# Dilated attention: query layout and the score product of the unit-stride group

## The chip, the cores and the metric

The kernel runs on one core of one Trainium2 chip. The metric is the device time of one execution in microseconds (us): 2904.6 us as the median of 3 runs of the kernel before (2903.54 to 2905.06).

## The reference, cut to what matters

Three blocks follow each other on 1024 tokens of width 1024: a first block with gated linear attention, sparse attention and pooling, then a "fox" attention block, then a dilated attention block. Everything is float32. The change lies in the dilated block alone:

```python
DIL_PATTERN = ((128, 1), (512, 4), (2048, 16))     # (window, dilation) of each of 3 groups
proj = h @ w_in                                    # q, k, v of 3 groups x 8 heads x 128, and a gate z
for g, (window, dilation) in enumerate(DIL_PATTERN):
    # keys t, t-d, ..., t-window; bias = -slope * distance; softmax of 1/sqrt(128) * q.k + bias
    o, lse = dilated_window_attention(q[:, :, g], k[:, :, g], v[:, :, g], slopes[g], window, dilation)
wts = softmax(stack(lses))                         # the groups are joined by their denominators
o = sum(wts * outs)
return (o * silu(z)) @ w_out
```

A query tile of 128 tokens sees at most 256 keys in group 0 (distance up to 128, the unit stride), and in groups 1 and 2 only keys of its own class, token number modulo 4 (group 2, with stride 16, is masked further inside its class).

## The kernel before, in words

**Passes.** The dilated block runs in 8 passes, one for each head, and each pass handles that head in all 3 groups. For a pass, 13 units of [128 channels x 1024 tokens] are made beforehand: queries and keys of 3 groups, values of 3 groups (each made transposed, "T", and then turned by TensorE, "X"), and the gate. A T unit is a product with 1024 x 128 weights: in each half of 512 tokens, 8 blocks of the contraction times three fp32r products (high and low parts; `products`, lines 904 to 906), so 24 matmuls of 128 stationary columns and 512 moving columns in a half. An X half is four 128x128 transposes (line 944). ScalarE takes each half out of PSUM (`projected`, line 1846), and there it also lays out the tokens.

**Layouts.** The tokens of keys and transposed values of groups 1 and 2 lie class by class: token t goes to column 256 * (t mod 4) + t // 4. Keys of group 0 stay in plain order. Queries of all three groups lie class by class inside each tile of 128: token 128 i + 4 u + c goes to column 128 i + 32 c + u (lines 1838 to 1840).

**A step.** The attention of a pass has 8 steps, one for a tile of 128 queries. The rows of scores belong to the four classes, 32 rows each. `scores(s, 0)` makes the scores of groups 2 and 1 (line 1371): for each class one matmul with 32 stationary columns (the 32 queries of the class) that writes 32 partitions of PSUM, which is a strip of 32 columns of the TensorE array. `scores(s, 1)` makes those of group 0 (line 1380): one matmul with 128 stationary columns and up to 256 moving columns (the keys). Each piece ends with one semaphore increment, `sdone`. VectorE adds the bias (`sums`, line 2470) and finds the maximum (line 2480), ScalarE takes the exponential (line 1918), TensorE transposes the probabilities (`transposes`, line 1401), ScalarE takes them out of PSUM (line 1928), and TensorE multiplies them by the values (`values`, line 1423), again four matmuls of 32 stationary columns for each block of keys. `turn` transposes the output (line 1390), and VectorE applies the gate (line 2514).

**The order on TensorE.** It is written out by hand in `one`: in step t come the turn of step t-2, the transposes of step t, `scores(t + 1, 1)`, then a first share of the projection of the next pass (`project(p + 1, part1)`), in steps with more than two chunks the first values and transposes among it, then more projection, `scores(t + 2, 0)`, the rest of the projection and the values. The last pass has no next pass; in its steps 3 to 6 the first rows of the output product stand in the place of the projection (`out_rows`), and in its steps 0 to 2 nothing stands there. Before the steps of a pass, `scores(0, 0)`, `scores(0, 1)` and `scores(1, 0)` are made, in all passes but the first with an X half behind the second of them. The projection for the next pass is cut so that in step 5 of a pass the first unit after `scores(t + 1, 1)` is an X half, and in the others a T half.

**Records in the trace.** A float32 matmul leaves two records with a weight load each; an fp32r matmul and a transpose leave one. The 64 matmuls of line 1380 (8 passes of 8 steps) are 128 records.

Of the kernel before, what the change touches and what calls it, by code (L numbers as in the profile page):

```python
# [16 lines left out]
P = 128  # L17
# [17 lines left out]
DIL_CLASSES = 4  # L35
DIL_ROWS = P // DIL_CLASSES
DIL_SPAN = T // DIL_CLASSES
# [271 lines left out]
def build(nc, a):  # L309
    ctx = ExitStack()  # L310
    with ctx:
# [3 lines left out]
        def ps(name, shape):  # L315
            return ctx.enter_context(nc.psum_tensor(name, shape, F32))
# [27 lines left out]
        score = ps("score", [P, 2, 1024])  # L344
# [42 lines left out]
        def wait_pass(eng, s, p, per, local):  # L387

            if p * per + local <= 0:
                return  # L390
            eng.wait_ge(s, p * per + local)
# [74 lines left out]
        def projected(areas, groups):  # L466

            def take(n=T):
                return (areas[0] if areas[0].at + n <= areas[0].end else areas[1]).take(n)
            r = {"q": [take() for _ in range(groups)], "k": [take() for _ in range(groups)]}  # L470
            r["v"] = [take().rearrange("p (t c) -> p t c", c=P) for _ in range(groups)]
            r["g"] = take()
            return r
# [6 lines left out]
        def pair_area(area, rows):  # L480
# [22 lines left out]
        vT = [DL.take(T) for _ in range(2)]  # L503
# [5 lines left out]
                    dil=[projected([DH, DL], 3) for _ in range(2)])  # L509
# [391 lines left out]
        def _(pe):  # L901
# [435 lines left out]
            def attention(kind, base, first):  # L1337
# [20 lines left out]
                def one(p, turn_, follow):  # L1358
                    Q = sets[kind][turn_]

                    def scores(s, piece):
                        i, hh, segs, _ = steps[s]

                        wait_pass(pe, S["sread"], p, N * pieces, (s - 1) * pieces + piece + 1)
                        for g, buf, c0, j0, nb, _ in segs:
                            if buf != piece:
                                continue
                            if kind == "dil" and g > 0:
                                for u in range(DIL_CLASSES):
                                    part = slice(u * DIL_ROWS, (u + 1) * DIL_ROWS)  # L1370
                                    mm = pe.matmul(score[part, 0, c0:c0 + nb * P],  # L1371
                                                   Q["q"][g][:, i * P + u * DIL_ROWS:i * P + (u + 1) * DIL_ROWS],
                                                   Q["k"][g][:, u * DIL_SPAN:u * DIL_SPAN + nb * P], start=True, stop=True)
                                continue
                            rows = slice(0, P) if kind == "dil" else slice(64 * hh, 64 * hh + 64)
                            c, end = c0, c0 + nb * P
                            while c < end:
                                w = min(512 - c % 512, end - c)
                                k0 = j0 * P + c - c0
                                mm = pe.matmul(score[:, 0, c:c + w], Q["q"][g][rows, i * P:(i + 1) * P],  # L1380
                                               Q["k"][g][rows, k0:k0 + w], start=True, stop=True)
                                c += w
                        mm.then_inc(S["sdone"], 1)

                    def turn(s, p=p):
# [46 lines left out]
                    for piece in range(pieces):  # L1432
                        scores(0, piece)
                    if p > 0:

                        project(p, [(NB - 1, 0, None)])
                        turn(N - 2, p - 1)
                        turn(N - 1, p - 1)
                    scores(1, 0)
                    if p > 0:  # L1440
                        project(p, [(NB - 1, 1, None)])
                    for t in range(N):
# [5 lines left out]
                        if pieces == 2 and t + 1 < N:  # L1448
                            scores(t + 1, 1)
# [135 lines left out]
        def _(act):  # L1585
# [220 lines left out]
            def attention(kind, base, rows):  # L1806
# [17 lines left out]
                def projected(p, turn_, units):  # L1824
                    Q = sets[kind][turn_]
                    roles = DIL_ROLES if kind == "dil" else PAIR_ROLES
                    for b, half, _ in units:
                        act.wait_ge(pass_done[half], p * NB + (base + b + 1))
                        role, g = roles[b]
                        if role == "vT":  # L1830
                            dst = vT[g % 2] if kind == "dil" else R["vT"]
                        else:
                            dst = Q["g"] if role == "g" else Q[role][g]
                        if role == "v":
                            dst = dst.rearrange("p t c -> p (t c)")
                        alone = kind == "dsa" or p > 0
                        src = (obanks if not alone and b == (1 if kind == "dil" else 0) else proj)[half][:, :]
                        if role == "q" and kind == "dil":
                            dst = dst[:, half * 512:half * 512 + 512].rearrange("p (i c u) -> p i u c", c=DIL_CLASSES, u=DIL_ROWS)
                            src = src.rearrange("p (i u c) -> p i u c", c=DIL_CLASSES, u=DIL_ROWS)  # L1840
                        elif role in ("k", "vT") and g > 0:
                            dst = dst.rearrange("p (c u) -> p u c", c=DIL_CLASSES)[:, half * P:(half + 1) * P]
                            src = src.rearrange("p (u c) -> p u c", c=DIL_CLASSES)
                        else:
                            dst = dst[:, half * 512:half * 512 + 512]
                        act.activation(dst, src, ACT.Copy, scale=scale if role == "q" else 1.0).then_inc(pass_free[half], 1)  # L1846
# [8 lines left out]
                def pair(p, turn_, follow):  # L1855
# [27 lines left out]
                    if kind == "dsa" and p == 0:  # L1883
                        projected(2, 2, [(b, half, None) for b, half in PAIR_HALVES[2:4]])
# [7 lines left out]
                    for i in range(NT):  # L1892
                        head, first_part, second_part, tail = pair_units(kind, p, i)
                        turned(i, 0)
                        if follow:
                            projected(next_pair(kind, p), set_of(kind, next_pair(kind, p)), head)
                        elif kind == "dsa":
                            for t in RESIDUAL_TURNS[i][0:1]:
                                residual_turned(t)
                        turned(i, 1)  # L1900
                        if i + 1 < NT:
                            exp(i + 1)
                        if follow:
                            projected(next_pair(kind, p), set_of(kind, next_pair(kind, p)),
                                      units_done([first_part, second_part] + tail))
                        else:
                            if kind == "dsa":
                                for t in RESIDUAL_TURNS[i][1:]:
                                    residual_turned(t)
                            split_rows(m, i)  # L1910
# [854 lines left out]
```

## Time and profile before

| what | value |
|---|---|
| median of 3 runs | 2904.6 us |
| the profiled execution (its span, from the first to the last instruction; no other time of it is given) | 2902.8 us |
| TensorE matmuls busy | 2792.1 us, 96% of the span |
| VectorE, ScalarE, GpSimd busy | 1184.7, 902.8, 1022.5 us |
| mean granted TensorE clock | 0.980 of 2.4 GHz |
| the eight dilated passes | about 1690 to 2693 us of the span |

Busy time says how much of a stretch an engine had at least one instruction under way. Matmuls are pipelined: the time that one takes from the engine is the distance from its start to the start of the next, not its own duration. In the timeline, neighbouring instructions of one line and operation are merged into one row with their number ("x16").

### The profile page before, as it was taken

The page shows a single profiled execution, that of the slowest core. Times are in us where ns is not written, and L with a number is a line of the kernel's source. Part 1 is how long each engine was busy: PE and PEld are TensorE (multiplying, and loading weights), DVE is VectorE, ACT ScalarE, POOL GpSimd, SP SyncE. Part 2 cuts the span into 40 slices and gives each one's busy share as a digit, 9 for nine tenths or more (in the row PEclk, how much of TensorE's full clock was granted, in tenths as well). Part 3 has the DMA queues.
Part 4 walks back from the last instruction along what each step waited for, and adds up shares of the span by engine and source line. Part 5 has one row for each costly group of instructions (what it writes and reads, how often), then busy time and mean ns, then how long its engine had stood idle before and what let it go on. Part 6 is the DMA issues. An engine that isn't in the chain of part 4 may idle for free.

```text
span 2902.8 us, 41142 instructions
## 1 busy us (share of the span) xinstructions
PE 2792.1 (96%) x16908; PEld 2166.9 (75%) x16908; DVE 1184.7 (41%) x2813; ACT 902.8 (31%) x1701; POOL 1022.5 (35%) x447
## 2 busy tenths in 40 slices
PE   7999998899999999998999999999999999999998
PEld 5766675567777777776887878888888888887887
DVE  6989997556433333335335011111112121114323
ACT  5322413552333343344123122222222222224112
POOL 2542481133322222223632433333333333333531
PEclk8999998999999999999999999999999999999999
DMA  4110121121211111112121111111111111113211
GB/s 114 39 30 22 30 69 51 48 91 38 67 51 38 38 50 52 52 44 95 58 79 53 56 39 37 50 39 44 37 51 45 37 44 44 44 42 141 66 51 65
DMA packets 221334, 155.56 MB, mean 54 GB/s; under 512 B 25254, under 2 KB 207948, under 8 KB 221020
## 3 DMA queue, kind: packets, MB, share of 16 engines
q1 hardware_dynamic: 210076, 122.55, 14.6%
q10 hardware_dynamic: 11072, 30.39, 3.0%
q8 instruction: 134, 2.20, 0.3%
q14 instruction: 52, 0.43, 0.0%
HBM read 133.45 MB, written 19.47 MB: 53 GB/s over the span
## 4 chain that ended last, share of the span: by engine, by line
PE 51%; DVE 2%; issue 1%; ACT 1%; DMA 0%; ACTq 0%; DVEq 0%
PE proj L904 14%; PE proj L906 14%; PE proj L905 14%; PE out L1423 2%; PE score L1371 1%; PE score L1401 1%; PE score L1380 1%; PE proj L944 1%; PE out L905 0%; PE out L906 0%; PE out L904 0%; PE out L1390 0%; DMA y_scratch<-arena 0%; DVE arena L2343 0%; DVE arena L2470 0%
## 5 line engine op out<-in xcount | busy, mean ns | idle before, releaser
L904 PE MATMUL proj<-act_hi,w_hi 128*128 128x512 f32 x2560 | 1033.7, 404 | 10.4 <-ACT hT L1846 4.4
L906 PE MATMUL proj<-act_hi,w_lo 128*128 128x512 f32 x2560 | 1005.8, 393 | 0.0
L905 PE MATMUL proj<-act_lo,w_hi 128*128 128x512 f32 x2560 | 1005.3, 393 | 0.0
L777 POOL TENSOR_TENSOR w_hi<-w_raw,ones 128x1024 fp32r<-128x1024 f32 x175 | 420.6, 2403 | 1598.6 <-PE proj L906 1596.4
L904 PEld LDWEIGHTS proj<-act_hi,w_hi 128*128 128x128 f32 x2560 | 486.3, 190 | 122.8 <-issue 17.2
L906 PEld LDWEIGHTS proj<-act_hi,w_lo 128*128 128x128 f32 x2560 | 485.3, 190 | 104.7
L905 PEld LDWEIGHTS proj<-act_lo,w_hi 128*128 128x128 f32 x2560 | 486.6, 190 | 95.8 <-issue 0.2
L779 POOL TENSOR_TENSOR w_lo<-w_raw,w_hi 128x1024 fp32r<-128x1024 f32 x175 | 432.2, 2470 | 13.7
L1846 ACT ACTIVATE arena<-proj 128x512 f32<-128x512 f32 x236 | 175.9, 754 | 669.5 <-PE proj L906 645.5
L2470 DVE SCALAR_TENSOR_TENSOR arena<-arena,score 128x256 f32<-128x256 f32 (+1 forms) x192 | 76.1, 427 | 717.7 <-PE score L1371 676.9
L1872 ACT ACTIVATE arena<-score 128x512 f32<-128x512 f32 (+3 forms) x264 | 115.7, 486 | 197.9 <-PE score L1232 197.4
L2343 DVE CUSTOM_DVE_ANT_0 arena<-arena,score 128x512 f32<-128x512 f32 (+3 forms) x160 | 80.8, 542 | 215.3 <-PE score L1218 215.3
L2300 DVE MAX8 arena<-arena 128x8 f32<-128x640 f32 (+5 forms) x176 | 162.5, 924 | 5.3
L1862 ACT ACTIVATE arena<-arena 128x256 f32<-128x256 f32 (+7 forms) x176 | 135.2, 770 | 87.4 <-DVE arena L2364 54.2
L2302 DVE MATCH_REPLACE8 arena<-arena 128x640 f32<-128x640 f32 (+5 forms) x176 | 159.4, 906 | 0.0
L1232 PEld LDWEIGHTS score<-ident,arena 128*128 128x128 f32 x792 | 87.1, 142 | 81.6 <-issue 40.6
L1846 ACT ACTIVATE hT<-proj 128x512 f32<-128x512 f32 x78 | 66.2, 851 | 246.4 <-PE proj L906 237.8
L1232 PE MATMUL score<-ident,arena 128*128 128x128 f32 x792 | 120.2, 285 | 9.7 <-ACT arena L1862 9.0
L1218 PE MATMUL score<-arena 64*128 64x512 f32 (+3 forms) x432 | 100.7, 543 | 5.8 <-DVE arena L2343 2.6
L904 PE MATMUL proj<-res_parts,w_hi 128*128 128x512 f32 x256 | 101.2, 395 | 0.0
L905 PE MATMUL proj<-res_parts,w_hi 128*128 128x512 f32 x256 | 101.2, 395 | 0.0
L906 PE MATMUL proj<-res_parts,w_lo 128*128 128x512 f32 x256 | 101.1, 395 | 0.0
(268 smaller groups left out, 2874.1 us busy)
## 6 DMA issues: line engine op xcount, KB each, us to landing
w_raw<-dil_w_in_dram SPq DMA_DIRECT2D x80, 512.0 KB, 3.7
w_raw<-fox_w_in_dram SPq DMA_DIRECT2D x32, 512.0 KB, 4.1
w_raw<-w_in_dram SPq DMA_DIRECT2D x23, 512.0 KB, 3.8
y_scratch<-arena ACTq DMA_DIRECT2D x21, 512.0 KB, 3.6
act_lo<-y_scratch SPq DMA_DIRECT2D x21, 512.0 KB, 6.2
arena<-decay_scratch ACTq DMA_DIRECT2D x16, 512.0 KB, 5.9
w_raw<-ple_w_gate_dram SPq DMA_DIRECT2D x16, 512.0 KB, 3.7
arena<-x_dram SPq DMA_DIRECT2D x12, 512.0 KB, 5.0
```

What stands on the lines that cost most here:

```text
L777: pool.tensor_tensor(hi, raw, one.unsqueeze(1).broadcast_to([P, KB, P]), ALU.mult).then_inc(w_hi_done, 1)
L779: pool.tensor_tensor(lo, raw, hi.bitcast(F32), ALU.subtract).then_inc(w_split, 1)
L904: pe.matmul(bank, hi, a_hi, start=first, stop=False)
L905: pe.matmul(bank, hi, a_lo, start=False, stop=False)
L906: return pe.matmul(bank, lo, a_hi, start=False, stop=last)
L1218: mm = pe.matmul(score[:, 0, hh * 512:hh * 512 + w], Q["q"][0][rows, i * P:(i + 1) * P], Q["k"][0][rows, lo:lo + w], start=True, stop=True)
L1232: mm = pe.transpose(score[:, 1, hh * 512 + b * P:hh * 512 + (b + 1) * P], R["p"][hh][i % 2][:, (b0 + b) * P:(b0 + b + 1) * P], ident[:, :])
L1846: act.activation(dst, src, ACT.Copy, scale=scale if role == "q" else 1.0).then_inc(pass_free[half], 1)
L1862: act.activation(R["p"][hh][i % 2][:, 0:width], R["p"][hh][i % 2][:, 0:width], ACT.Exp, bias=R["st"][:, s:s + 1], scale=-1.0, accum_out=R[ ...
L1872: act.activation(R["pT"][hh][:, q % 2, 0:nb * P], score[:, 1, hh * 512:hh * 512 + nb * P], ACT.Copy).then_inc(S["te"], 1)
L2300: dve.max(top8, scores[:, 0:w]).then_inc(IX["top"], 1)
L2302: dve.match_replace(row, top8, row, -3e38).then_inc(IX["top"], 1)
```

## The change

Queries of all three groups are laid out as the keys of groups 1 and 2 are, class by class over all 1024 tokens: token t goes to column 256 * (t mod 4) + t // 4. The slice of 32 queries of a class and a tile is still contiguous. The scores of group 0 are made as those of groups 1 and 2, by four matmuls of 32 stationary columns, each of which writes its 32 partitions; all four have the same moving columns, the keys of group 0 (`at = j0 * P`). The order of the work and all semaphores stay.

```diff
@@ scores(s, piece), TensorE
-                            if kind == "dil" and g > 0:
-                                for u in range(DIL_CLASSES):
-                                    part = slice(u * DIL_ROWS, (u + 1) * DIL_ROWS)
-                                    mm = pe.matmul(score[part, 0, c0:c0 + nb * P],
-                                                   Q["q"][g][:, i * P + u * DIL_ROWS:i * P + (u + 1) * DIL_ROWS],
-                                                   Q["k"][g][:, u * DIL_SPAN:u * DIL_SPAN + nb * P], start=True, stop=True)
-                                continue
-                            rows = slice(0, P) if kind == "dil" else slice(64 * hh, 64 * hh + 64)
-                            c, end = c0, c0 + nb * P
-                            while c < end:
-                                w = min(512 - c % 512, end - c)
-                                k0 = j0 * P + c - c0
-                                mm = pe.matmul(score[:, 0, c:c + w], Q["q"][g][rows, i * P:(i + 1) * P],
-                                               Q["k"][g][rows, k0:k0 + w], start=True, stop=True)
-                                c += w
+                            for u in range(DIL_CLASSES):
+                                part = slice(u * DIL_ROWS, (u + 1) * DIL_ROWS)
+                                at = u * DIL_SPAN if g > 0 else j0 * P
+                                mm = pe.matmul(score[part, 0, c0:c0 + nb * P],
+                                               Q["q"][g][:, u * DIL_SPAN + i * DIL_ROWS:u * DIL_SPAN + (i + 1) * DIL_ROWS],
+                                               Q["k"][g][:, at:at + nb * P], start=True, stop=True)
                         mm.then_inc(S["sdone"], 1)
@@ projected(p, turn_, units), ScalarE
-                        if role == "q" and kind == "dil":
-                            dst = dst[:, half * 512:half * 512 + 512].rearrange("p (i c u) -> p i u c", c=DIL_CLASSES, u=DIL_ROWS)
-                            src = src.rearrange("p (i u c) -> p i u c", c=DIL_CLASSES, u=DIL_ROWS)
-                        elif role in ("k", "vT") and g > 0:
+                        if role == "q" and kind == "dil" or role in ("k", "vT") and g > 0:
                             dst = dst.rearrange("p (c u) -> p u c", c=DIL_CLASSES)[:, half * P:(half + 1) * P]
                             src = src.rearrange("p (u c) -> p u c", c=DIL_CLASSES)
```

## Rows read from the trace of the kernel before

**Rows 1.** Span and mean granted TensorE clock of the core.

```profile
core 0: 2902.8 us, clock 0.980
```

**Rows 2.** Third pass: stretch; busy time of TensorE, weight loads, VectorE, ScalarE, GpSimd; clock; DMA.

```profile
1964.00:2101.00 137.00, 136.85 (x1003) 111.01 (x995) 22.44 (x57) 34.98 (x55) 47.43 (x21) 1.00 0.15 43
```

**Rows 3.** Whom TensorE waited for, 1690 to 2693 us: total, times, longest.

```profile
PE score L1401 <- ACT arena L1918: 2.0, 7, 0.9
PE out L1390 <- DVE arena L2493: 1.9, 3, 1.3
```

**Rows 4.** TensorE's timeline, a step of the third pass: start, us, instruction, number.

```profile
2002.71 0.39 PE L906 MATMUL proj<-act_hi,w_lo 128*128 128x512 f32 x1
2003.02 0.65 PE L1371 MATMUL score<-hT 128*32 128x128 f32 x16
2003.48 0.40 PE L1423 MATMUL out<-arena 128*32 128x128 f32 x8
2003.70 0.84 PE L1423 MATMUL out<-hT,arena 128*32 128x128 f32 x24
2004.47 0.33 PE L1390 MATMUL out<-ident,arena 128*128 128x128 f32 x1
2004.64 0.60 PE L1401 MATMUL score<-ident,arena 128*128 128x128 f32 x4
2005.07 0.60 PE L1380 MATMUL score<-hT 128*128 128x256 f32 x2
2005.32 0.58 PE L904 MATMUL proj<-act_hi,w_hi 128*128 128x512 f32 x1
2005.74 0.39 PE L905 MATMUL proj<-act_lo,w_hi 128*128 128x512 f32 x1
```

**Rows 5.** TensorE's timeline, steps 4 and 5 of the first pass.

```profile
1791.57 1.07 PE L1371 MATMUL score<-hT 128*32 128x256 f32 x16
1792.46 0.62 PE L1423 MATMUL out<-arena 128*32 128x128 f32 x16
...
1794.70 0.60 PE L1380 MATMUL score<-hT 128*128 128x256 f32 x2
1795.14 0.60 PE L944 MATMUL proj<-ident,arena 128*128 128x128 f32 x4
1795.67 1.07 PE L1371 MATMUL score<-hT 128*32 128x256 f32 x16
```

**Rows 6.** TensorE's timeline, step 1 of the last pass.

```profile
2657.91 0.60 PE L1380 MATMUL score<-arena 128*128 128x256 f32 x2
2658.44 0.64 PE L1371 MATMUL score<-arena 128*32 128x128 f32 x16
2658.90 1.06 PE L1423 MATMUL out<-arena 128*32 128x128 f32 x32
```

**Rows 7.** TensorE's timeline, start of the second pass.

```profile
1826.67 0.62 PE L1371 MATMUL score<-arena 128*32 128x128 f32 x16
1827.22 0.49 PE L1380 MATMUL score<-arena 128*128 128x128 f32 x2
1827.55 0.60 PE L944 MATMUL proj<-ident,arena 128*128 128x128 f32 x4
```

**Rows 8.** TensorE's timeline behind the last pass; in brackets the idle time and what ended it.

```profile
2694.47 0.50 PE L904 MATMUL proj<-act_hi,w_hi 128*128 128x512 f32 x1 [0.56 <-DVE act_lo L2518]
2694.80 0.40 PE L905 MATMUL proj<-act_lo,w_hi 128*128 128x512 f32 x1
```

**Rows 9.** The page's group of weight loads of line 904: total, mean ns of one.

```profile
L904 PEld LDWEIGHTS proj<-act_hi,w_hi 128*128 128x128 f32 x2560 | 486.3, 190 | 122.8 <-issue 17.2
```

**Rows 10.** ScalarE's timeline: eviction of a query half, then of a group 1 key half.

```profile
1836.27 1.10 ACT L1846 ACTIVATE hT<-proj 128x512 f32<-128x512 f32 x1 [4.09 <-PE proj L906]
...
1884.70 1.13 ACT L1846 ACTIVATE hT<-proj 128x512 f32<-128x512 f32 x1 [4.14 <-PE proj L906]
```

## The prediction

> **What bounds the kernel now.** I read the span and the clock first: 2902.8 us at a mean granted clock of 0.980 [rows 1]. Then the busy time by stretch, one stretch for each dilated pass: in the third pass TensorE has something under way in 136.85 of 137 us, VectorE in 22.44, ScalarE in 34.98 and GpSimd in 47.43, at clock 1.00 [rows 2]. Then the list of waits: over all eight passes TensorE's two largest sums of waiting are 2.0 and 1.9 us [rows 3]. So in these 1000 us TensorE alone sets the end: what its stream gains or loses there, the kernel gains or loses, and the other engines have two thirds of the time or more to spare.
>
> Busy time doesn't tell what a change in that stream costs, since a matmul's record is longer than what it takes from the engine. For that I read one step in TensorE's timeline, start against start [rows 4]. The four transposes of line 1401 take 5.07 - 4.64 = 0.43 us, so 0.109 for 128 moving columns. Eight records in strips of 32 columns (line 1423) take 3.70 - 3.48 = 0.22, so four of them run side by side: a round of four takes 0.109 as well. From the scores of group 0 (line 1380, two records of 256 columns) to the second projection matmul are 5.74 - 5.07 = 0.67 us, and the work in between is 2 x 0.219 and one projection matmul at 0.227, together 0.665. Nothing is lost there: the step goes from transposes to these scores and on to the projection at full width, without a gap.
>
> In the first part of the step something is lost. From the last projection matmul to the scores of group 0 are 5.07 - 2.71 = 2.36 us. The work is 0.227, then 48 records in strips (12 rounds of 0.109, so 1.31), one transpose (0.109) and four (0.436): 2.08. The other 0.28 us is what it costs to go from full width to strips and back once. I call that a visit to the strips.
>
> **What the change does to the stream.** The scores of group 0 leave the full width and become a visit of their own wherever full-width work stands on both sides of them. They are 64 matmuls.
>
> *The matmuls themselves: no change.* Before: two records of 256 columns, 0.438 us. After: two rounds of four strips. A round of 256 columns is read where groups 2 and 1 have such widths: 16 records, four rounds, take 2.46 - 1.57 = 0.89 us [rows 5], with 0.025 of it from the first round (below), so 0.216 for one. That all four strips read the same keys at once is new for scores, but the values of group 0 do that already (line 1425: `Q["v"][0][:, j]` for all four), and they are among the rounds of 0.109 in [rows 4]. The weight loads go from two of 128 columns to eight of 32, beside the round before.
>
> *Going in: 0.115 us.* The nearest row is the last pass, where scores of group 0 are followed by strips with no other kind of work between: 8.44 - 7.91 = 0.53 us for 0.438 of work, so the strips start 0.09 late; and their four rounds take 8.90 - 8.44 = 0.46 instead of 0.436 [rows 6]. Together 0.115.
>
> *Coming out into the projection: 0.22 us, the one price that no row of before shows directly.* The nearest row goes from strips to full-width scores, which load real data as the projection does: four rounds from 6.67 should end at 7.10, the scores start at 7.22 (0.115 late), and their two records of 128 columns take 7.55 - 7.22 = 0.33 instead of 0.218 (0.11 more) [rows 7]. So 0.115 passes until the array is empty and another 0.11 in which the weight load isn't hidden. The second part is also seen for the projection itself: where it starts after a wait, its first matmul takes 4.80 - 4.47 = 0.33 instead of 0.227, so 0.10 more [rows 8]. Bounds: below, 0.115, if only the emptying counts and the weights come beside it; above, 0.115 and a whole weight load of 0.19 [rows 9], so 0.305. I take 0.22, the row that has the same kind of load.
>
> *Coming out into transposes: 0.165 us*, the visit of 0.28 in [rows 4] less 0.115 for going in; that visit ends in a transpose.
>
> The Trainium skill has a price for the same thing. TensorEngine Tiling (Array Packing), section Key Properties, says that changing the tiling mode drains the engine, and TensorE: Matmul & The Clock Gate, section Single matmul latency, gives a warm matmul (398 + N) / 2.4 ns, so some 166 ns that no neighbour hides. By these two, as an estimate, a visit costs 0.33 us wherever it ends and the change 53 x 0.33 = 17.5 us; the rows give 0.28 and 0.335 by what comes behind, and the sum below goes by them.
>
> *How many visits.* In the seven passes with a following one, `scores(t + 1, 1)` is issued in steps 0 to 6, always behind transposes and ahead of the next pass's projection: 49 times. In step 5 an X half (transposes) comes first, 7 times; in [rows 5] that step is seen with full width on both sides, 5.14 - 4.70 = 0.44 for the scores, no gap. The other 42 go into the projection. In the last pass, steps 3 to 6 go into rows of the output product, 4 more; in steps 0 to 2 strips follow at once, so the way in is only made earlier, at no price in TensorE's time. The eight at the starts of passes follow strips: there the change between two widths moves behind them, and comes out into transposes, 0.05 us cheaper; TensorE then waits for VectorE's or ScalarE's part of the first rows, so I count nothing.
>
> Sum: 46 x 0.335 = 15.4, and 7 x 0.28 = 2.0, so 17.4 us more.
>
> *Where it could be hidden.* It would have to meet a wait of TensorE that ends by something else. In the passes there is next to none [rows 2, 3]. The last pass waits for VectorE and ScalarE in its early steps; four visits lie behind these, and the scores of group 0 in steps 0 to 2 come 0.115 later into that chain. That is 0.3 us either way.
>
> *The rest of the edit: nothing.* The queries' eviction writes with another stride, the one that keys of group 1 have: 1.10 us against 1.13 [rows 10], on an engine busy a quarter of the time, and each eviction has 4 us of idle time before it. The slices of queries for the weight loads stay contiguous. No semaphore, transfer or queue entry is added; the weight tiles' loads on SP's queue and their splitting on GpSimd wait for TensorE and move with it. VectorE gets each group 0 piece 0.1 us later, with a whole share of projection before its result is needed.
>
> Against the span of the profiled execution, the forecast is 2902.8 + 17.4 = 2920.2. The median of the runs lies 1.8 us above that span, and with it the forecast is 2904.6 + 17.4 = 2922.0 us, 0.6% slower. About 0.2%, or 5.8 us, is what a measurement of this kernel can tell from no change.
>
> **Rivals.**
>
> *The weight load hides* (chance 0.12). The projection's first weights are loaded while the last strips run out. For it: behind full-width scores that load does run beside the matmul [rows 4]. Against it: no load in [rows 7, 8] did so. Then every visit costs 0.23, and the time is 2904.6 + 53 x 0.23 = 2916.8.
>
> *Not slower* (chance 0.07). The loss in [rows 4] would belong to the change from fp32r to float32 and back, or to the waits at these places, and not to the strips; group 0's scores lie between float32 work, so a visit there would cost nothing. It decides at one place: the start of the projection matmul behind these scores. If that interval stays at 0.67 us, the time stays at 2904.6, or falls by the 7 x 0.22 us that the pass starts would lose, to 2903. Against it: [rows 6, 7] have float32 on both sides and lose 0.115 and 0.22 all the same.
>
> *The four strips don't run side by side when all read the same keys* (chance 0.04). At the worst they run one after the other: 64 x 2 x 3 x 0.219 = 84 us, so 3006; with 0.1 us more for each round, 128 x 0.1 = 13 us, so 2935. The rounds in [rows 4] speak against any of it. The Trainium skill's TensorE: Matmul & The Clock Gate, section Measured speedup vs the span model, has only 2.38-fold speed for three column strips. By that rule, as an estimate, a round takes 3 / 2.38 = 1.26 times as long as one full-width matmul, which makes 7 us more here, 2929; the trace of this kernel disagrees, with 0.109 for either.
>
> **How the numbers follow.** The forecast as worked out has 0.77, at 2922.0. The range reaches down past the rival at 2916.8, to 2914, and up to the upper bound for coming out, 0.115 + 0.305 = 0.42 for a visit, 46 x 0.42 + 2.0 = 21.3, so 2926. Outside lie "not slower" and the strips that don't overlap, 0.11 together. Slower by over 0.2% (above 2910.4) is everything but "not slower": 0.93. Of its 0.07, 0.05 is within 0.2% and 0.02 faster by more, a size for which no row speaks.
>
> **What would show it.** In the profile after, the scores of group 0 stand in eight records of 128x32 with 256 columns, at a starting distance of about 0.007 us in a group of four and 0.22 from round to round; they start some 0.09 later behind the transposes of line 1401 than now; and from their start to the second projection matmul it is about 0.91 us (0.025 + 0.438 + 0.22 + 0.227) where it was 0.67. A pass takes about 2.3 us more (6 x 0.335 + 0.28), nearly all in these places, and the stretches before 1690 us and behind the passes stay as they are. If the pass grows by 1.6 us, the weight load hid; if it doesn't grow, the price of a visit isn't that of the strips; if rounds take over 0.22 us, the strips get in each other's way. VectorE's, ScalarE's and GpSimd's busy times should not move by more than 1 us.

## The result and the profile after

The changed kernel takes 2921.04 us as the median of 4 runs (2919.73 to 2924.07), the kernel before 2904.07 (4 runs). The ratio is 1.0058, with a 95% interval of 1.0044 to 1.0072: slower, by 17 us.

The profiled execution of the changed kernel is the slowest of its four (2924.07 us, span 2922.3), so its span lies 19.5 us above [rows 1], 2.5 more than the medians do. Lines have moved: 1423 is 1414 now, 1390 is 1381, 1401 is 1392, and the scores of all three groups are line 1371. Span and clock of the core:

```profile
core 0: 2922.3 us, clock 0.982
```

First, where the 19.5 us lie. VectorE has one operation in each pass that makes the gate's factor (line 2538, after the change 2526). The view of one line gives the first and the last start of these eight, so seven passes lie between. Before:

```profile
L2538 DVE SCALAR_TENSOR_TENSOR arena<-arena x8: 1216/1226/1227, 1694.5 to 2656.1; 128x1024 f32<-128x1024 f32 x8
```

After:

```profile
L2526 DVE SCALAR_TENSOR_TENSOR arena<-arena x8: 1215/1216/1217, 1695.7 to 2672.8; 128x1024 f32<-128x1024 f32 x8
```

A pass takes (2656.1 - 1694.5) / 7 = 137.4 us before and (2672.8 - 1695.7) / 7 = 139.6 after. Seven passes are 15.5 of the 19.5 us. Ahead of them lie 1.2, and from the last of these starts to the end (249.5 us against 246.7) lie 2.8.

Second, where the 2.2 us of a pass lie. TensorE's timeline of the step that [rows 4] shows, in the changed kernel:

```profile
2008.79 0.39 PE L906 MATMUL proj<-act_hi,w_lo 128*128 128x512 f32 x1
2009.11 0.64 PE L1371 MATMUL score<-hT 128*32 128x128 f32 x16
2009.57 0.40 PE L1414 MATMUL out<-arena 128*32 128x128 f32 x8
2009.79 0.84 PE L1414 MATMUL out<-hT,arena 128*32 128x128 f32 x24
2010.56 0.33 PE L1381 MATMUL out<-ident,arena 128*128 128x128 f32 x1
2010.72 0.60 PE L1392 MATMUL score<-ident,arena 128*128 128x128 f32 x4
2011.25 0.64 PE L1371 MATMUL score<-hT 128*32 128x256 f32 x8
2011.82 0.50 PE L904 MATMUL proj<-act_hi,w_hi 128*128 128x512 f32 x1
2012.16 0.40 PE L905 MATMUL proj<-act_lo,w_hi 128*128 128x512 f32 x1
```

Start against start: up to the transposes nothing differs from [rows 4]. The transposes then take 1.25 - 0.72 = 0.53 us where they took 0.43, so the strips start 0.10 late. From the scores of group 0 to the second projection matmul are 2.16 - 1.25 = 0.91 us where they were 0.67. The step as a whole, from 8.79 to 12.16, takes 3.37 us where it took 3.03: 0.34 more. The second projection matmul starts 2.16 - 1.82 = 0.34 after the first instead of 0.227. The weight load (PEld) of the first shows why. Before, it started at 2005.29, while the scores still ran (their two records end their share at 2005.07 + 0.44 = 2005.51); now it starts at 2011.82, 0.57 us behind the start of the strips and 0.11 behind the end of their share, and isn't hidden. Before, then after:

```profile
2005.29 0.19 PEld L904 LDWEIGHTS proj<-act_hi,w_hi 128*128 128x128 f32 x1
2011.82 0.19 PEld L904 LDWEIGHTS proj<-act_hi,w_hi 128*128 128x128 f32 x1 [0.41 <-issue]
```

Step 5 of the first pass, where transposes follow (compare [rows 5]):

```profile
1796.73 0.82 PE L1392 MATMUL score<-ident,arena 128*128 128x128 f32 x6
1797.48 0.64 PE L1371 MATMUL score<-hT 128*32 128x256 f32 x8
1798.05 0.66 PE L944 MATMUL proj<-ident,arena 128*128 128x128 f32 x4
1798.63 1.07 PE L1371 MATMUL score<-hT 128*32 128x256 f32 x16
```

Six transposes of 0.109 are 0.65 us and take 0.75 here, so 0.10 on the way in. The scores take 0.57 instead of 0.44, and the four transposes 0.58 instead of the 0.53 of before. Together 0.10 + 0.13 + 0.05 = 0.28.

One step of each pass pays less. In step 0, from the transposes to the second projection matmul (before, then after):

```profile
2104.44 0.55 PE L1401 MATMUL score<-ident,arena 128*128 128x128 f32 x3 [0.15 <-ACT arena L1918]
2105.57 0.39 PE L905 MATMUL proj<-act_lo,w_hi 128*128 128x512 f32 x1
2112.17 0.55 PE L1392 MATMUL score<-ident,arena 128*128 128x128 f32 x3 [0.20 <-ACT arena L1906]
2113.55 0.39 PE L905 MATMUL proj<-act_lo,w_hi 128*128 128x512 f32 x1
```

These are 1.13 us before and 1.38 after, so 0.25 more and not 0.34. Before, this step took 0.74 us from the scores to the second projection matmul, and not the 0.67 of [rows 4].

Third, no wait of TensorE took this up. From 1700 us to the start of the last pass, the only one that the lists show is for the exponential, and it grew (total, times, longest; before, then after):

```profile
PE score L1401 <- ACT arena L1918: 0.6, 4, 0.2
PE score L1392 <- ACT arena L1906: 1.2, 6, 0.2
```

Fourth, the 2.8 us of the last pass. The busy time by stretch (columns as in [rows 2]) in its steps 2 and 3:

```profile
2680.00:2684.00 4.00, 2.26 (x45) 1.30 (x37) 3.83 (x10) 1.95 (x4) 3.22 (x3) 1.00 1.13 458
2684.00:2688.00 4.00, 4.00 (x26) 2.46 (x26) 1.91 (x5) 2.27 (x4) 2.52 (x2) 0.57 0.94 401
```

Behind a stretch in which TensorE was busy for 2.26 of 4 us, most of the next one runs at 1.2 GHz: its mean granted clock is 0.57 of 2.4 GHz. Six projection matmuls and 16 records of scores stand there, and the same work follows once more in the next step, at full clock:

```profile
2684.08 0.80 PE L904 MATMUL proj<-act_hi,w_hi 128*128 128x512 f32 x1
2684.67 0.63 PE L905 MATMUL proj<-act_lo,w_hi 128*128 128x512 f32 x1
2685.10 0.63 PE L906 MATMUL proj<-act_hi,w_lo 128*128 128x512 f32 x1
...
2688.09 1.05 PE L1414 MATMUL out<-arena 128*32 128x128 f32 x32
...
2690.55 0.50 PE L904 MATMUL proj<-act_hi,w_hi 128*128 128x512 f32 x1
...
2693.02 1.49 PE L1414 MATMUL out<-arena 128*32 128x128 f32 x48
```

From the first of these matmuls to the values it takes 4.01 us here and 2.47 there, so 1.5 are lost to the clock. With four visits at 0.335, 1.3 us, that makes the 2.8. The fall needs no added strip: the first experiment has it too (below), and the profile of e4_strips64, with as many visits as the changed kernel, has none.

### The profile page after: what moved, and what is told of

It is laid out like the page before. It is cut to its first block, busy times and chain, and to the rows that moved or that the text cites. A ratio compares the mean times of both kernels' runs of the same rounds, so it can differ in the third digit from the quotient of the medians.

```text
span 2922.3 us, 41910 instructions
## 1 busy us (share of the span) xinstructions
PE 2810.3 (96%) x17292; PEld 2155.3 (74%) x17292; DVE 1188.4 (41%) x2813; ACT 902.9 (31%) x1701; POOL 1022.5 (35%) x447
## 4 chain that ended last, share of the span: by engine, by line
PE 51%; DVE 1%; issue 1%; ACT 1%; DMA 0%; ACTq 0%; DVEq 0%
PE proj L904 14%; PE proj L906 14%; PE proj L905 14%; PE score L1371 2%; PE out L1414 2%; PE score L1392 1%; PE proj L944 1%; PE out L905 0%; PE out L906 0%; PE out L904 0%; PE out L1381 0%; DMA y_scratch<-arena 0%; DVE arena L2331 0%; DVE arena L2458 0%; DVE arena L2468 0%
```

## The experiments

The theory: the whole loss is the price of 53 added visits to the strips, that is of changing the array's division and back. The rivals: the new layout costs something; four matmuls of 32 columns cost more in themselves; the price depends on the number of strips or belongs to these scores wherever they stand. The experiments ran in three groups, on three chips, each group together with the kernel before, whose runs there spread over about 0.4%. So the ratio to these runs is given, and the length of a pass, from the line that makes the gate's factor, in one profile of each kernel. From the second pass on, the passes of a profile agree within 0.05 us; there the kernel before takes 137.38 us and the changed one 139.59. (In e7_start and e10_start_filled this line moves to a later place in passes two to seven; the first and the last start, from which the mean is taken, keep theirs.)

**The layout alone, for two groups** (e1_layout). At full width the kernel loads the 128 queries of a tile as one slice, and in the new layout they lie in four places; so groups 1 and 2 alone are moved, and group 0 keeps its layout.

```diff
-  Q["q"][g][:, i * P + u * DIL_ROWS:i * P + (u + 1) * DIL_ROWS],
+  Q["q"][g][:, u * DIL_SPAN + i * DIL_ROWS:u * DIL_SPAN + (i + 1) * DIL_ROWS],
...
-  if role == "q" and kind == "dil":
+  if role == "q" and kind == "dil" and g == 0:
...
-  elif role in ("k", "vT") and g > 0:
+  elif role in ("q", "k", "vT") and g > 0:
```

> The queries of groups 1 and 2 lie class by class over all tokens, those of group 0 stay in their old layout and their scores at full width. My theory, that the whole loss is the 53 added changes from full width to strips and back: no change, 2904 us, within 2. The rival, that the layout has a part in it (slower evictions or weight loads at the new stride): two thirds of that part show, so over 2907; if the layout were all of it, 2915.

Measured: ratio 0.9993 (0.9982 to 1.0003), and passes of (2657.2 - 1695.4) / 7 = 137.4 us:

```profile
L2538 DVE SCALAR_TENSOR_TENSOR arena<-arena x8: 1216/1226/1226, 1695.4 to 2657.2; 128x1024 f32<-128x1024 f32 x8
```

The layout of these two groups costs nothing that shows; e3_one_visit below has the new layout in all three. In its last pass stands the fall of the clock, at full-width scores of group 0, behind a stretch as idle as in the changed kernel:

```profile
2663.00:2667.00 4.00, 2.06 (x49) 1.18 (x41) 2.88 (x8) 1.68 (x3) 4.00 (x2) 0.99 0.72 265
2667.00:2671.00 4.00, 4.00 (x13) 3.06 (x13) 2.95 (x9) 1.99 (x5) 2.90 (x2) 0.58 0.91 393
```

**The strips alone** (e2_strips): old layout, scores of group 0 by four matmuls.

```diff
-  if kind == "dil" and g > 0:
+  if kind == "dil":
...
-  Q["k"][g][:, u * DIL_SPAN:u * DIL_SPAN + nb * P], start=True, stop=True)
+  Q["k"][g][:, (u * DIL_SPAN if g > 0 else j0 * P):(u * DIL_SPAN if g > 0 else j0 * P) + nb * P],
+            start=True, stop=True)
```

> Old layout of the queries, and the scores of group 0 by four matmuls of 32 stationary columns, in the old place. My theory: all of the loss, 53 visits, 0.333 us each where the projection follows and 0.285 where transposes follow, so 2921 us, within 2. The rival, that the layout has a part in it: below 2918.

Measured: ratio 1.0051 (1.0036 to 1.0066), which is 14.8 us on the 2908.53 of the kernel before in its group, and passes of (2672.0 - 1695.2) / 7 = 139.5 us, within 0.1 of the changed kernel:

```profile
L2539 DVE SCALAR_TENSOR_TENSOR arena<-arena x8: 1216/1216/1217, 1695.2 to 2672.0; 128x1024 f32<-128x1024 f32 x8
```

**The same strips, without visits of their own** (e3_one_visit): the changed kernel with the two calls side by side. The sequence of pieces and semaphores stays.

```diff
   scores(1, 0)
+  scores(1, 1)
...
-  if pieces == 2 and t + 1 < N:
-      scores(t + 1, 1)
...
   if t + 2 < N:
       scores(t + 2, 0)
+      scores(t + 2, 1)
```

> The changed kernel, with the scores of group 0 of a tile issued right behind those of groups 2 and 1 of the same tile, so that they share one visit to the strips. My theory, that the price is that of changing the width: the 53 visits vanish and the time is that of the kernel before, 2904 us, within 2, and from projection to projection a step loses 0.28 us as in the kernel before, no longer 0.616. The rival, that four matmuls of 32 columns cost more in themselves (more instructions, the same keys read by four strips): still 2918 or more.

Measured: ratio 0.9996 (0.9986 to 1.0006), passes of (2663.6 - 1701.1) / 7 = 137.5 us. The first of them is 138.1: in the later passes the gate's factor waits for ScalarE, in the first it doesn't. From the second on a pass is (2663.6 - 1839.24) / 6 = 137.4, as in the kernel before:

```profile
L2526 DVE SCALAR_TENSOR_TENSOR arena<-arena x8: 1226/1226/1226, 1701.1 to 2663.6; 128x1024 f32<-128x1024 f32 x8
1839.24 1.23 DVE L2526 SCALAR_TENSOR_TENSOR arena<-arena 128x1024 f32<-128x1024 f32 x1 [0.93 <-ACT arena L1929]
```

and in TensorE's timeline of the same step as above

```profile
2010.12 0.39 PE L906 MATMUL proj<-act_hi,w_lo 128*128 128x512 f32 x1
2010.44 1.07 PE L1371 MATMUL score<-hT 128*32 128x128 f32 x24
2011.33 0.40 PE L1414 MATMUL out<-arena 128*32 128x128 f32 x8
...
2012.49 0.60 PE L1392 MATMUL score<-ident,arena 128*128 128x128 f32 x4
2012.84 0.48 PE L904 MATMUL proj<-act_hi,w_hi 128*128 128x512 f32 x1
2013.16 0.39 PE L905 MATMUL proj<-act_lo,w_hi 128*128 128x512 f32 x1
```

Sixteen records of 128 columns and eight of 256 take 1.33 - 0.44 = 0.89 us: four rounds of 0.109 and two of 0.219 are 0.875, which leaves 0.015 for the way in. So group 0's four strips run side by side although all read the same keys, and the step takes 3.16 - 0.12 = 3.04 us, the 3.03 of [rows 4]. The matmuls themselves are no dearer; their place is.

**Two strips of 64 columns** (e4_strips64), old layout, old place.

```diff
+  if kind == "dil":
+      for v in range(2):
+          mm = pe.matmul(score[64 * v:64 * v + 64, 0, c0:c0 + nb * P],
+                         Q["q"][g][:, i * P + 64 * v:i * P + 64 * v + 64],
+                         Q["k"][g][:, j0 * P:j0 * P + nb * P], start=True, stop=True)
+      continue
```

> Old layout and order, with the scores of group 0 by two matmuls of 64 stationary columns, so in two strips of 64. My theory, that what costs is the change of the array's division, whatever the division: 53 visits at about 0.33 us, 2921 us, within 3. The rival, that the price grows with the number of strips or instructions: about half of it, 2912 or less.

Measured: ratio 1.0057 (1.004 to 1.0074), passes of (2670.0 - 1692.7) / 7 = 139.6 us:

```profile
L2544 DVE SCALAR_TENSOR_TENSOR arena<-arena x8: 1214/1216/1217, 1692.7 to 2670.0; 128x1024 f32<-128x1024 f32 x8
```

Two strips cost as much as four. In the timeline the scores take 0.58 us and the first projection matmul 0.34, as above:

```profile
2008.35 0.65 PE L1377 MATMUL score<-hT 128*64 128x256 f32 x4
2008.93 0.50 PE L904 MATMUL proj<-act_hi,w_hi 128*128 128x512 f32 x1
2009.27 0.39 PE L905 MATMUL proj<-act_lo,w_hi 128*128 128x512 f32 x1
```

**Another neighbour behind the strips** (e5_transposes_behind, a single run): in the changed kernel, the scores of group 0 ahead of the transposes.

```diff
+  if pieces == 2 and t + 1 < N:
+      scores(t + 1, 1)
   transposes(t, 0)
   transposes(t, 1)
-  if pieces == 2 and t + 1 < N:
-      scores(t + 1, 1)
```

> The changed kernel, with the scores of group 0 moved ahead of the transposes of the step, so that their strips come out into transposes and not into the projection. By the price by pieces (0.115 in, 0.165 out into transposes, 0.22 out into the projection): in steps 2 to 6 a visit of 0.28 in place of 0.333; in step 1 none, since nothing stands between the values and these scores; in step 0 it lies in front of transposes that wait for ScalarE anyway. So a pass takes 137.4 + 5 x 0.28 = 138.8 us, up to 139.1 if step 0 isn't hidden, where the changed kernel takes 139.6. If a price belonged to the scores of group 0 wherever they stand, a pass stays at 139.6.

Measured: 2913.86 us in its only run, against 2907.25 for the kernel before in its group, and passes of (2666.0 - 1693.4) / 7 = 138.9 us, between the 138.8 and the 139.1 that the price by pieces allows. This mean alone doesn't tell five visits at 0.28 from five at 0.335. But here too only the first pass is longer (139.55), and from the second on a pass is (2666.0 - 1832.95) / 6 = 138.84 us:

```profile
L2526 DVE SCALAR_TENSOR_TENSOR arena<-arena x8: 1225/1226/1226, 1693.4 to 2666.0; 128x1024 f32<-128x1024 f32 x8
1832.95 1.23 DVE L2526 SCALAR_TENSOR_TENSOR arena<-arena 128x1024 f32<-128x1024 f32 x1 [0.52 <-ACT arena L1929]
```

That is 1.46 us above the kernel before, so 0.29 for each of the five visits. Steps 0 and 1 add nothing. In TensorE's timeline of the fourth pass, both kernels take 4.13 us from the pass's first scores to the second projection matmul of step 0, and 2.38 from the end of step 0's projection to that of step 1.

Then I used the price the other way, to take visits out of the kernel before.

**One visit less in step 5** (e6_step5). Before the change, scores of groups 2 and 1 and values are kept apart in this step by an X half and a T half of projection.

```diff
+  if follow and t + 2 < N:
+      project(p + 1, tail)
   if t + 2 < N:
       scores(t + 2, 0)
-  if follow and t + 2 < N:
-      project(p + 1, tail)
```

> The kernel before, with the rest of the projection in step 5 put ahead of the scores of groups 2 and 1, so that these and the values of the step share one visit. My theory: one visit less in each of seven passes, a pass falls from 137.4 to 137.1 us, the time by 7 x 0.28 = 2.0 us. If a visit's price isn't a thing of its own that can be taken away by order alone: no change in the pass.

Measured: ratio 1.0004 (0.9996 to 1.0013); a pass is longer, not shorter: (2658.1 - 1694.4) / 7 = 137.7. My expectation missed a wait. The two X halves now stand side by side (eight transposes), and the T half behind them asks for the bank of the first before ScalarE has emptied it:

```profile
1932.63 1.04 PE L944 MATMUL proj<-ident,arena 128*128 128x128 f32 x8
1934.00 0.47 PE L904 MATMUL proj<-act_hi,w_hi 128*128 128x512 f32 x1 [0.34 <-ACT hT L1846]
```

Eight transposes end their share at 1932.63 + 0.87 = 1933.50, and the projection starts at 1934.00.

**And the start of a pass filled** (e7_start): as e6_step5, and from the second pass on the first two halves of projection come ahead of the first transposes, on TensorE (below) and in ScalarE's evictions.

```diff
+  if follow and t == 0 and p > 0:
+      project(p + 1, part1)
   transposes(t, 0)
...
-  if follow:
+  if follow and (t > 0 or p == 0):
       project(p + 1, part1)
```

> As the last one, and in the second to seventh pass the first two halves of projection stand ahead of the first transposes, in TensorE's order and in ScalarE's, so that the wait for the first exponential (0.3 to 0.4 us) is filled. A pass at 136.7 us, the time 4 us below the kernel before (0.14%).

Measured: ratio 1.0016 (1.0007 to 1.0025), slower; passes of (2660.7 - 1692.1) / 7 = 138.4 us. The wait for the exponential is gone, and a longer one stands in its place, since ScalarE takes out the X half only behind that exponential:

```profile
1826.74 0.66 PE L944 MATMUL proj<-ident,arena 128*128 128x128 f32 x4
1828.37 0.47 PE L904 MATMUL proj<-act_hi,w_hi 128*128 128x512 f32 x1 [0.98 <-ACT arena L1848]
```

**The same two edits on e3_one_visit** (e8_strips_start).

> The same two edits on the variant of the changed kernel whose scores of all groups share one visit. Its visits are as many as in the last one, so a pass at 136.7 us and the same time, 4 us below the kernel before; with a price of the strips themselves, more than that.

Measured: ratio 1.0014 (1.0004 to 1.0023), passes of (2661.9 - 1694.9) / 7 = 138.1 us. The expectation failed, as that of e7_start did, by waits: TensorE's projection waits for ScalarE's eviction (3.6 us in six waits, 0.6 the longest), and here also for weights that GpSimd splits (line 779; 3.2 us in seven, 0.5 the longest). So it says nothing on whether strips could be cheaper at the same place; e3_one_visit does.

**Both waits removed.** First the rest of the projection in step 5 goes behind the values, which keeps strips between the two X halves (e9_rest_behind):

```diff
-  if follow and t + 2 < N:
-      project(p + 1, tail)
...
   for c in range(0 if len(chunks[t]) <= 2 else 2, 4):
       values(t, c)
-  if follow and t + 2 >= N:
+  if follow:
       project(p + 1, tail)
```

> The kernel before, with the rest of the projection in step 5 put behind the values instead of ahead of the scores of groups 2 and 1. These scores and the values share a visit, and the two X halves have strips between them, so that ScalarE has taken out the first before the projection asks for its bank. A pass at 137.1 us (137.4 less one visit of 0.28), the time 2.0 us below the kernel before. If what e6_step5 lost was not the wait for that eviction: 137.4 or more.

Measured: passes of (2652.9 - 1693.4) / 7 = 137.1 us, one visit less, as expected; the ratio of 0.9993 (0.9984 to 1.0003) can't tell 2 us from none.

```profile
L2536 DVE SCALAR_TENSOR_TENSOR arena<-arena x8: 1214/1224/1226, 1693.4 to 2652.9; 128x1024 f32<-128x1024 f32 x8
```

Then with the edit of e7_start, and ScalarE empties the first X half ahead of the exponential (e10_start_filled):

```diff
+  if p > 0:
+      projected(p, turn_, [(NB - 1, 0, None)])
   exp(0)
...
-      projected(p, turn_, [(NB - 1, half, None) for half in range(2)])
+      projected(p, turn_, [(NB - 1, 1, None)])
```

> As e9_rest_behind, and from the second pass on the first two halves of the next projection stand ahead of the first transposes, and ScalarE takes out the first X half of the pass ahead of the first exponential instead of behind it. What e7_start lost was TensorE's 0.98 us wait for that eviction; without it the wait for the exponential, 0.37 us, and some of the 0.17 us before it are filled. Pass at 136.6 to 136.8 us, the time 4 to 5 us below the kernel before. If the exponential's wait comes back in another place: 137.1 as in e9_rest_behind.

Measured: 2901.07 us against 2905.96 for the kernel before, ratio 0.9978 (0.9965 to 0.999); passes of (2650.5 - 1693.5) / 7 = 136.7. This version is 0.2% faster than the kernel before, and with that faster than both kernels. Of TensorE's waits for these evictions, none is left in the passes of this run.

```profile
L2542 DVE SCALAR_TENSOR_TENSOR arena<-arena x8: 1216/1644/1647, 1693.5 to 2650.5; 128x1024 f32<-128x1024 f32 x8
```

## Why the prediction was right, and where it wasn't

*The bound.* TensorE's stream sets the time of the passes: what was added to it came out at the end, 15.5 us in seven passes. No wait there took any of it up.

*The price.* Going in, 0.115 was forecast and 0.115 to 0.125 is seen (0.10 at the start, 0.015 to 0.025 in the first rounds). Coming out into the projection, the one price without a row of before, was taken as 0.22 from a neighbour that loads real data; 0.57 - 0.44 - 0.025 = 0.105 for the emptying and 0.34 - 0.227 = 0.11 for the weight load make 0.22. With it fell the rival in which the weight load hides. Coming out into transposes is cheaper: 0.28 in step 5 of the changed kernel, and 0.29 by the passes of e5_transposes_behind, where the strips stand between the transpose of the output and the transposes of the probabilities.

*The Trainium skill on the visit.* The timelines show a gap at each change of width, 0.10 us on the way in and 0.105 on the way out, and e4_strips64 shows it for 64 columns too. That a change of tiling mode drains the engine (the Trainium skill, TensorEngine Tiling (Array Packing), section Key Properties) agrees with this. The estimate from the Trainium skill's TensorE: Matmul & The Clock Gate, section Single matmul latency, 0.33 us for a visit wherever it ends, fits the 0.34 into the projection and is too much for the 0.28 into transposes.

*The count.* 46 x 0.335 and 7 x 0.28, 17.4 us, against 17.0 between the medians. The passes alone were forecast at 6 x 0.335 + 0.28 = 2.3 us each and took 2.2. The small rest lies in step 0, which was counted at 0.335 and took 0.25: the prediction read one step, in which nothing is lost between the scores of group 0 and the projection, and took it for all, and in step 0 of the kernel before 0.07 us was lost there already. What lost it, no run shows. The starts of passes, counted at nothing, cost nothing: the way out is 0.05 us cheaper, and the wait for the exponential behind it is 0.05 longer (0.20 for 0.15).

*The rivals.* "Not slower" named its place, the 0.67 us from the scores to the second projection matmul: they became 0.91. Strips that get in each other's way: the rounds stay at 0.219 with the same keys (e3_one_visit), so these four lose nothing. The 2.38-fold speed that the Trainium skill's TensorE: Matmul & The Clock Gate, section Measured speedup vs the span model, has for three column strips doesn't hold for them. That the change would cost by its layout: e1_layout and e2_strips put all of it on the strips.

*What missed.* The prediction said that the stretches ahead of and behind the passes stay as they are and that no engine's busy time moves by over 1 us. In the profiled execution VectorE's rose by 3.7 us in all, from 1184.7 to 1188.4. Of this 2.6 lie ahead of 1690 us and none in the seven passes, and e1_layout, without an added strip, has 1188.3. And 1.2 us came ahead of the passes. TensorE's first scores of the dilated block start between 1687 and 1697 us in the profiles of the study, whatever the kernel, so neither is put down to the change. The last pass was forecast to lose 1.3 us, within 0.3, but lost 2.8 in this execution: the fall of the clock, 1.5 us, wasn't forecast. With the 1.2 us ahead of the passes it explains why the profiled execution lies above the sum. Whether the other three runs had such a fall isn't on record, so how close the 17.4 comes to the 17.0 is in part luck.

## What to carry to other kernels

Ask of each small matmul what stands on both sides of it: where the array is divided differently from its neighbours, about 0.3 us are added (0.25 to 0.34 here, with two strips as with four), so work of one division belongs side by side, and a full-width matmul among full-width ones should stay so. Price that by start against start in the timeline, since TensorE's busy share stayed at 96% through all of this. And when a reordering fills a wait, look at what the moved work waits for on the engine that empties its bank: two of the orders tried here lost more to that than they had gained.

## What the hardware showed that I had not expected

Two strips of 64 columns cost as much as four of 32: passes of 139.6 us either way. And of the 0.34 us, almost nothing lies in the strips themselves. 0.10 lie ahead of them and the rest behind: the weights of the next projection matmul are loaded only when the strips have run out, while behind the full-width scores of before that load started 0.22 us ahead of their end.

And the granted clock fell to 1.2 GHz for most of 4 us in the last pass of four of the twelve profiles, in the two shown here behind a stretch where TensorE was busy for 2.1 to 2.3 of 4 us. The profiled run of before has such a stretch in its last pass as well (2.25 of 4 us) and no fall there, and e3_one_visit has none behind 1.77 of 4 us; the runs don't show what decides it. Projection matmuls then start 2685.10 - 2684.67 = 0.43 us apart instead of 0.23, as the timeline of the changed kernel's last pass shows above.
